# Moving the first-residual squares, rests and gain folds by one step between two projections

### What does this kernel compute?

```python
x = x + rms_norm(out, g_post[layer])          # out = y @ a_w_out, layer 0
if layer == N_A_LAYERS - 1:
    s = rms_norm(x, kv_norm)
    k_new = (s @ w_k).reshape(B, T, KV_HEADS, HEAD_DIM)
    v_new = (s @ w_v).reshape(B, T, KV_HEADS, HEAD_DIM)

def rms_norm(x, g):
    xf = x.astype(jnp.float32)
    y = xf * lax.rsqrt(jnp.mean(xf * xf, axis=-1, keepdims=True) + EPS)
    return (y * g.astype(jnp.float32)).astype(x.dtype)
```

### What does the change do?

No instruction is added or removed; their order on four engines is changed. On ScalarE `x1_split` for the first half comes one unit earlier, on VectorE `x1_rest` likewise; on TensorE `square_sum` comes one unit (in the second half: one tile) later. On GpSimd the first fold comes after the last but one add of a square instead of before it. The two copies of the first half's strips out of PSUM, and the weight split behind them, come at tile 11 of the second half instead of at tiles 6, 8 and 9.

```diff
--- before.py
+++ after.py
@@ -725,12 +725,10 @@
                 pool.wait_ge(sq_sum, B_FULL + hs)
                 pool.tensor_tensor(T[:, 6, cols], T[:, 6, cols], T[:, 4 + hs % 2, cols], ALU.add).then_inc(sq_sum, 1)
 
-            for hs in range(2 * B_SPLIT - 2):
+            for hs in range(2 * B_SPLIT - 1):
                 add_half_square(hs)
-            fold_first(0)
-            add_half_square(2 * B_SPLIT - 2)
-            fold_first(1)
-            fold_first(2)
+            for n in range(3):
+                fold_first(n)
             add_half_square(2 * B_SPLIT - 1)
             fold_first(3)
 
@@ -978,8 +976,8 @@
                     first_sums(0)
                 if v == 3 * B_SPLIT + 1:
                     first_spread(0)
-                if v > X1_AT:
-                    square_sum(0, v - X1_AT - 1)
+                if v >= X1_AT + 2:
+                    square_sum(0, v - X1_AT - 2)
 
             def first_head(h, kt, s):
 
@@ -992,6 +990,7 @@
             pe.wait_ge(w_low, D0 + 1)
             for kt in range(UT):
                 first_head(0, kt, 0)
+            square_sum(0, BH_UNITS - X1_AT - 2)
             first_sums(1)
             pe.wait_ge(w_low, D0 + 3)
             for kt in range(UT):
@@ -1003,7 +1002,7 @@
                     ins = first_head(0, kt, s)
                     if kt == KD - 1:
                         ins.then_inc(kv_half, 1)
-                if kt >= BH_UNITS - X1_AT - 1:
+                if kt > BH_UNITS - X1_AT - 2:
                     square_sum(0, kt)
             for kt in range(KD):
                 for s in range(2):
@@ -1012,7 +1011,9 @@
                     ins = first_head(1, kt, s)
                     if kt % UT == UT - 1:
                         ins.then_inc(unit_done, 1)
-                square_sum(1, kt)
+                if kt:
+                    square_sum(1, kt - 1)
+            square_sum(1, KD - 1)
 
             zs, later_sum, o_sum = Z[:, 0], Z[:, 1, 0], Z[:, 1, 1]
 
@@ -1551,22 +1552,21 @@
                     half_square_b(v // 3 - 1)
                 if v == 3 * B_SPLIT + 1:
                     first_root(0)
-                if v > X1_AT:
-                    x1_split(0, v - X1_AT - 1)
+                if v >= X1_AT:
+                    x1_split(0, v - X1_AT)
             half_high_b(BH_UNITS + 2)
             half_square_b(2 * B_SPLIT - 1)
-            for o in range(BH_UNITS - X1_AT - 1, KD):
+            for o in range(BH_UNITS - X1_AT, KD):
                 x1_split(0, o)
             first_root(1)
             half_high_b(BH_UNITS + 3)
             for o in range(KD):
                 x1_split(1, o)
-                if o in (UT - 2, UT):
-                    which = (o - UT + 2) // 2
-                    act.wait_ge(kv_half, which + 1)
-                    act.wait_ge(ms_done, 2 + which)
-                    nc.scalar.activation(T[:, 6 + which, half(0)], PS[:, which, 0, 0:HALF], ACT.Copy)
-                if o == UT + 1:
+                if o == UT + 3:
+                    for which in range(2):
+                        act.wait_ge(kv_half, which + 1)
+                        act.wait_ge(ms_done, 2 + which)
+                        nc.scalar.activation(T[:, 6 + which, half(0)], PS[:, which, 0, 0:HALF], ACT.Copy)
                     high(D0 + 4, 0, 0, done=D0 + 1, folded=True)
             for which in range(2):
                 act.wait_ge(unit_done, D0 + 3 + which)
@@ -2168,14 +2168,14 @@
                     first_scale(0)
                 if v >= X1_AT:
                     x1_tile(0, v - X1_AT)
-                if v >= X1_AT + 2:
-                    x1_rest(0, v - X1_AT - 2)
+                if v > X1_AT:
+                    x1_rest(0, v - X1_AT - 1)
             half_out_b(2 * B_SPLIT - 1)
             half_low_b(BH_UNITS + 2)
             for o in range(BH_UNITS - X1_AT, KD):
                 x1_tile(0, o)
-            for o in range(BH_UNITS - X1_AT - 2, KD):
-                x1_rest(0, o)
+                x1_rest(0, o - 1)
+            x1_rest(0, KD - 1)
             first_norm(1)
             half_low_b(BH_UNITS + 3)
             first_scale(1)
```

### What did one profiled run look like?

The page is one execution under the profiler, slowest core; times in us unless marked ns, Lnnn a source line. Parts: engine busy times, 40 slices in busy tenths (PEclk is TensorE's granted clock), DMA queues, the critical chain, the costliest instruction groups (busy, mean ns, idle before and its releaser), DMA issues.

```text
span 1801.6 us, 35789 instructions
## 1 busy us (share of the span) xinstructions
PE 1741.8 (97%) x14139; PEld 1672.5 (93%) x14139; DVE 1070.4 (59%) x1811; ACT 867.8 (48%) x1371; POOL 236.5 (13%) x185
## 2 busy tenths in 40 slices
PE   6999999999999999999999999999998999999997
PEld 5999999999999999998899999999997888799995
DVE  4775556765557632369867576575665666632366
ACT  4444433444444422344466666666675555722343
POOL 2000000000000010013132222222321111001111
PEclk9999999999999999999999999999999999999997
DMA  8323222322322233664522222222224777623565
GB/s 241 119 72 93 82 88 86 96 79 82 93 81 82 77 85 87 183 174 138 179 84 61 81 66 65 81 62 59 83 60 139 217 230 218 181 73 91 139 180 186
DMA packets 311570, 205.97 MB, mean 114 GB/s; under 512 B 8992, under 2 KB 287664, under 8 KB 311344
## 3 DMA queue, kind: packets, MB, share of 16 engines
q1 hardware_dynamic: 308524, 194.86, 37.4%
q0 software_dynamic: 2864, 9.15, 1.4%
q10 hardware_dynamic: 68, 0.41, 0.1%
HBM read 188.42 MB, written 15.97 MB: 113 GB/s over the span
## 4 chain that ended last, share of the span: by engine, by line
PE 88%; DVE 6%; issue 2%; ACT 2%; DMA 1%; SPq 0%; ACTq 0%; POOL 0%; DVEq 0%
PE PS L793 24%; PE PS L795 24%; PE PS L794 24%; PE Z L1131 2%; PE Z L1141 1%; PE Z L793 1%; PE Z L795 1%; PE Z L794 1%; DVE T L2208 1%; DMA xin<-in_x_prompt_dram 1%; PE Z L1165 1%; PE Z L1318 1%; PE Z L1037 1%; DVE WS L1862 1%; PE Z L1068 1%
## 5 line engine op out<-in xcount | busy, mean ns | idle before, releaser
L793 PE MATMUL PS<-U,WS 128*128 128x272 f32 x3680 | 1081.3, 294 | 12.6 <-DVE WS L1862 3.3
L795 PE MATMUL PS<-U,WS 128*128 128x272 f32 x3680 | 1066.6, 290 | 0.0
L794 PE MATMUL PS<-U,WS 128*128 128x272 f32 x3680 | 1063.2, 289 | 0.0
L793 PEld LDWEIGHTS PS<-U,WS 128*128 128x128 f32 x3680 | 695.7, 189 | 22.3 <-issue 11.1
L794 PEld LDWEIGHTS PS<-U,WS 128*128 128x128 f32 x3680 | 695.9, 189 | 1.9
L795 PEld LDWEIGHTS PS<-U,WS 128*128 128x128 f32 x3680 | 694.8, 189 | 0.0
L1862 DVE TENSOR_TENSOR WS<-raw,WS 128x1024 fp32r<-128x1024 f32 (+1 forms) x202 | 251.1, 1243 | 310.3 <-ACT WS L1350 307.3
L1350 ACT ACTIVATE WS<-raw 128x1024 fp32r<-128x1024 f32 (+1 forms) x204 | 211.4, 1037 | 464.2 <-PE PS L795 464.1
L678 POOL TENSOR_TENSOR raw<-raw,GN 128x1024 f32<-128x1024 f32 x76 | 149.5, 1967 | 536.8 <-DMA raw<-in_b_w_in_dram 462.7
L697 POOL COPY T<-T 128x544 f32<-128x544 f32 x2 | 1.7, 860 | 611.6 <-ACT T L1489 562.4
L2220 DVE TENSOR_TENSOR T<-T,Z 128x256 f32<-128x256 f32 (+1 forms) x64 | 33.2, 518 | 60.8 <-PE Z L1047 60.2
(11 more groups left out here) (318 smaller groups left out, 2163.1 us busy)
## 6 DMA issues: line engine op xcount, KB each, us to landing
raw<-in_a_w_in_dram SPq DMA_DIRECT2D x80, 512.0 KB, 3.9
raw<-in_b_w_in_dram SPq DMA_DIRECT2D x64, 512.0 KB, 4.0
raw<-in_a_w_out_dram SPq DMA_DIRECT2D x32, 512.0 KB, 3.9
KPG<-in_cache_k_dram SPq DMA_DIRECT2D x64, 256.0 KB, 3.1
raw<-in_b_w_out_dram SPq DMA_DIRECT2D x32, 512.0 KB, 3.9
VPG<-in_cache_v_dram SPq DMA_DIRECT2D x60, 256.0 KB, 3.0
T<-scratch_x SPq DMA_DIRECT2D x64, 136.0 KB, 3.0
RAW<-in_a_w_out_dram SPq DMA_DIRECT2D x12, 512.0 KB, 4.0
```

The source lines that it names most:

```text
L793: pe.matmul(psum, w_hi, x_hi, start=first, stop=False)
L794: pe.matmul(psum, w_hi, x_lo, start=False, stop=False)
L795: return pe.matmul(psum, w_lo, x_hi, start=False, stop=last)
```

### How long did it take before?

| | before |
|---|---|
| median of 3 runs | 1802.5 us (1801.1 to 1803.34) |
| profiled execution, its own time | 1803.34 us |
| its span in the profile | 1801.6 us |
| TensorE matmul busy | 1741.8 us (97%) |
| VectorE busy | 1070.4 us (59%) |
| ScalarE busy | 867.8 us (48%) |
| GpSimd busy | 236.5 us (13%) |
| granted TensorE clock, mean of the core | 0.989 |

### What was predicted before the run?

TensorE was taken to bound this stretch. About 4 us of loop stalls, 4 us more for the fold and what follows, and 1 to 2 us in the second half gave about +9 us: 1811 us, 8 times in 10 between 1803 and 1818.

### Did it help?

The edit cost 1.0% of the run time.

The changed kernel takes 1821.3 us (median of 4 runs, 1817.9 to 1822.5) against 1802.9 us: 1.0101 times as long, 95% interval 1.0084 to 1.0118, that is 18.2 us more (15.1 to 21.3).

The account below looks back on a forecast made before the run.

Parts of the forecast that it names:

- The serial loop: First half, ScalarE and VectorE: split, rest, tile, U copy, square in turn; about 11 us a strip where TensorE needs 8.9.
- The square sum coming one unit later: First half, TensorE: the later sum cuts the time by which ScalarE is ahead to about 3 us.
- some 10 us of lag: Loss over the roughly five strips left in the first half; partly hidden by ScalarE's lead, leaving about 4 us of stalls.
- the loop and the handover together: About 4 us of stalls in the strips, then about 4 us at the next strip's first weights and first_sums(1).
- The fold behind the add: GpSimd's first fold, 2.05 us, waits for an add, delaying the next strip's first weights and first_sums(1): about 4 us more.
- Slow matmuls: TensorE behind first_spread(1): named only as shrinking, because rests and squares are done earlier; no cost in the sum.
- The second half of the tokens: The square one step later and two copies beside a weight split there cost 1 to 2 us.
- The way to the other side: TensorE's 2.57 us wait for first_spread(1) and slow matmuls behind it shrink, loop lag stays hidden: 1798 us; chance of faster 0.10.

### Why the prediction had the direction right and the size wrong

The main cause is the order of ScalarE. With the U copy and square made in the same iteration as the tile, a unit's turn is serial: weight split on ScalarE, its rest and the tile on VectorE, U copy and square on ScalarE, and only then the next weight split. The trace shows 3.88 us for such a turn and 11.03 us for a strip of three units, where TensorE needs 8.89. With only that moved in the kernel before, it took 11.2 us more (95% interval 8.3 to 14.3); with only that put back in the changed kernel, it took 1807.5 us instead of 1821.3. Most of the rest comes from the second half of the tokens: with only the late square sums and the late copies there, the kernel took 5.4 us more (3.1 to 7.8). Together 16.6 us, of 18.2 measured; the forecast was 9, with a range that ended at 1818 us.

- The serial loop, foreseen at about 3.9 us a turn, 2.9 for a 4-tile unit and 11 us a strip: shown, 3.88 and 11.03.
- The square sum coming one unit later was to cut ScalarE's lead: this did not matter. In the changed kernel ScalarE waits for no square sum of the first half; the loop is late already. With ScalarE's U copy and square put back it does wait for them, up to 1.76 us at a time, and the stretch from first_spread(0) to first_spread(1), the products that spread the norms of the two halves, was still within 1.0 us of before.
- The steps that failed: of some 10 us of lag, ScalarE's lead was to hide all but 4, and the matmuls behind the new waits were given no cost. TensorE's waits for weights inside the loop were indeed small, 0.75, 0.15 and 1.47 us. But lag that a lead hides is here only put off. At the end of the loop TensorE needs the last products of that same loop, the first key/value weights and, for first_sums(1), the last add of a square, and there it waited 4.12 and 4.89 us. By the last but one add ScalarE and VectorE were 8.9 us later than before, counted from first_spread(0) (47.29 against 38.38 us), and by the last one 13.1 us (61.83 against 48.70). For the loop and the handover together I forecast 8 us; the stretch up to first_spread(1) grew by 13.7. Of these, 8.4 us are idle time: 11.4 us of new waits, less 3.1 us of old ones that went. That this lies near 8 is luck, as the waits fell in other places than forecast and those that went were not in the sum. The other 5.3 us are the same 399 matmuls running longer, at a granted clock of 0.93 for the whole stretch instead of 1.00.
- The fold behind the add, foreseen with what follows at 4 us: with only the fold's place put back the kernel took 1821.0 us, the same. The fold is 2 us; put back into the loop, it ran beside a VectorE operation that took 2.16 us instead of 0.50, and that strip took 12.69 us instead of 11.04. So its cost moved and did not go, and the waits that I gave to its new place belong to the loop's lag: with ScalarE's order put back and the fold left in its new place, TensorE did not wait for the first weights and waited 1.7 us for the add.
- Slow matmuls, not in the sum, 5.3 us: the prediction named them only as something that would go, behind first_spread(1). TensorE's granted clock was 0.97 in the 4.3 us in which it mostly waited for the first weights, 0.67 in the 4.7 us behind that wait, and 0.56 in the 7.7 us behind the wait for the add, as the windows of the changed kernel show (columns: window, length, busy time and instructions of PE, PEld, DVE, ACT and POOL, granted clock, DMA share, GB/s). A share of 1.00 is the level of 2.4 GHz, 0.50 that of 1.2 GHz.

```profile
846.00:850.30 4.30, 0.21 (x1) 0.00 (x0) 1.79 (x2) 1.06 (x1) 4.30 (x3) 0.97 0.28 86
850.30:855.00 4.70, 4.67 (x25) 4.67 (x26) 3.25 (x4) 1.70 (x3) 1.75 (x1) 0.67 0.01 3
...
860.30:868.00 7.70, 7.45 (x32) 7.02 (x32) 7.08 (x15) 1.90 (x4) 3.99 (x3) 0.56 0.24 68
```

- The second half of the tokens, foreseen at 1 to 2 us: mis-sized, 5.8 us in its stretch when changed alone. In the changed kernel the stretch behind first_spread(1) grew by 3.2. Square sums there span 13.99 us for ten tiles (876.58 to 890.57), 1.40 us a tile; before it was 1.21. The changed kernel's timeline shows why. The square of one tile waits for a sum that TensorE now does one product later; the U copy follows that square, the rest follows the U copy, and TensorE's next product needs that rest.

```profile
880.03 0.43 ACT L1546 ACTIVATE T<-Y 128x272 f32<-128x272 f32 x1 [0.82 <-PE Z L970]
880.37 0.42 ACT L1541 ACTIVATE U<-Y 128x272 fp32r<-128x272 f32 x1
...
880.82 0.44 DVE L2158 TENSOR_TENSOR U<-Y,U 128x272 fp32r<-128x272 f32 x1 [0.23 <-ACT U L1541]
```

  On top of it both copies and a weight split stand between a square and a U copy at tile 11, and TensorE waits 2.99 us once, the longest of that stretch. Moved alone, the square sums cost 4.5 us (2.2 to 6.9) and the copies 3.2 us (1.6 to 5.0). The traces of these two show less, 3.4 and 0.3 us in the stretch, so how the cost divides between them stays open.
- The way to the other side that the prediction named, a shorter wait for first_spread(1), did happen: from 2.57 us to none. In the changed kernel the part behind it grew by 3.2 us only, where the same changes alone made 5.8. The difference is that of the matmuls behind first_spread(1): 6.2 us from there to the next square sum at a granted clock of 1.00, instead of 8.9 us at 0.64 before. It was far too small to turn the sum.

### What carries over to other kernels?

When two in-order engines feed each other twice in one iteration, add up the whole turn across both lists, not the busy time of each: here VectorE was busy for 49.0 and ScalarE for 29.0 of the 70.2 us between the two spreads, and a turn still took 3.88 us. When an engine works one iteration behind the other, that offset keeps the loop open; taking it out of one list can close the loop. And follow the lag to the end of the loop: here the lead hid it until the next stage asked for the loop's last results, and most of the waiting came there (9.0 of 11.4 us). Then price the matmuls behind each new wait too; here they cost 5.3 us beside 8.4 us of idle time.

### What did the runs show of the hardware?

VectorE operations stretch beside GpSimd's. The first operation of a tile (L2152) takes 0.50 us in most tiles of the changed kernel and took 2.15 at 850.20, ending at 852.35, just behind a fold that ran from 849.16 to 852.05. The Trainium skill, "SBUF — State Buffer", section "SBUF: two separate sides", says that VectorE and GpSimd share a pair of ports, held by one of them for a whole instruction, and that a VectorE operation with two inputs in SBUF is among those concerned, against a GpSimd operation that reads SBUF. The trace agrees: the operation reads two tiles from SBUF, and it ended 0.3 us behind the fold.

The same wait does not always cost the same clock. Behind the wait of about 3.0 us in the second half, four executions show granted clocks of 0.75 (changed kernel), 0.75 (only the late square sums and copies of the second half), 0.62 (changed kernel with ScalarE's U copy and square put back) and 1.00 (changed kernel with the fold put back) over the next 5.5 to 7.6 us. From the end of that wait to the second norm they took 7.6, 7.7, 8.3 and 6.1 us: against the one at full clock, the wait cost 1.5 to 2.3 us beyond its own length in the other three.
